# A hybrid decoder layer on one core: a new beginning, bias read in reverse, and another order of softmax, inverse and halves

## The chip, the core and the metric

The kernel runs on one core of a Trainium2 chip. The metric is device time in microseconds of one execution, the median of several. TensorE (PE) does matrix products, VectorE (DVE) and ScalarE (ACT) read and write SBUF and PSUM, GpSimd (POOL) works on SBUF, SyncE (SP) issues most DMAs. Engines have a queue each, run it in order, and wait for one another by semaphores.

## The reference

One layer over x of 512 tokens by 1024. All products are in float32.

```python
h = rmsnorm(x, attn_norm); proj = h @ w_in      # qa ka va qb kb vb zb bb ab gl
# (a) differential attention, 8 heads, two maps of width 64 each
qa = rmsnorm(qa, qnorm) * 64**-0.5; ka = rmsnorm(ka, knorm)
logits = qa . ka + bias_table[rel_bucket(q_pos - k_pos)], causal
w = softmax(logits)[0] - lam * softmax(logits)[1]
oa = rmsnorm(w @ va, subln) * (1 - lam_init)
# (b) gated delta rule, 8 heads, chunks of 64
qb, kb, vb = silu(causal_dwconv4(...)); qb, kb = l2norm(qb) * 128**-0.5, l2norm(kb)
beta = sigmoid(bb); g = -exp(a_log) * softplus(ab + dt_bias); g = cumsum in the chunk
A = I + strict_lower(beta k k^T decay)          # 64 x 64, solved for u and w
state scan: v_new = u - w @ state; o = (q e^g) @ state + intra @ v_new; state = ...
ob = rmsnorm(o, onorm) * silu(zb)
x += (sig(g0) * (oa @ w_br_a) + sig(g1) * (ob @ w_br_b)) @ w_out
# FFN 2 x 2816 with a causal conv of width 3, then the per-layer embedding
x += (silu(ug) * uv) @ w_down;  x += sigmoid(rmsnorm(x) @ w_ple_gate) * (p @ w_ple_proj)
```

## The kernel before

**Large products.** A weight matrix is cut into chunks of 128 columns (512 KB). SP loads a chunk into a raw buffer (`load`, four raw buffers in turn), POOL makes its high part by a cast to fp32r (`w_hi`) and its low part by a subtraction in four pieces (`w_lo`; together `both`), or ACT does the cast (`high`) and POOL the rest. A chunk's product is 8 k-steps of three matmuls of 512 columns: w_hi with x_hi, w_hi with x_lo, w_lo with x_hi (L567). A `Fill` holds the chunks that are due and hands them out in steps of three matmuls: `f.step(n)` puts n steps between other work on PE. How many steps stand between is written by hand (`STEPS`, tuples of numbers, named `before` and `scan` in `turn`).

**The beginning.** SP loads four x tiles (the constants after the first), then the chunk `ba`, whose first 16 columns are the two gates of (b), then the key chunks. ACT forms each tile's root mean square, DVE scales the tile, PE transposes it (L611, L620; six blocks wait in the banks `IN_BANKS`, two come after), ACT and DVE split it into hn_hi and hn_lo (`h_split`). PE transposes the parameters, multiplies the T5 table with a one-hot matrix into a line of 384 biases per head (the line product, L616), and runs the gate chunk as a whole chunk. The line goes to DRAM and comes back skewed as `slope`, one row shifted by one per partition; PE multiplies it with a flip matrix (L646), since the shift runs the wrong way, and DVE copies the result into `bias`. Key chunks 3 and 4 are issued behind this round trip. The gates go through a chain of DVE, ACT and PE to the cumulated decays, whose rows also go to DRAM and back (`key_rows`).

**Keys.** Each of eight key chunks gets a conv and silu (`conv`, `first_tap`, `finish_silu`), its 64x64 products (`key_products`), and on DVE the lower part (`lower`).

**Lead and turns.** `gather` transposes the diagonal 32-blocks of all heads so that 31 substitution steps (`substitute`, L1818 and L1820) can solve them at once on DVE. The lead (`lead_turn`) does head 0's attention beside them, and at its end DVE transposes back: once for `dd`, once for `li` (`turn_back`, L1825 and L1827). Turn h (`turn`) does the attention of head a = h + 1 beside the scan of head h. Attention of a head goes in four stages of 128 rows: `scores` on PE (L703), `maxima` on DVE (adds the bias, L1713), `softmax` on ACT, `combine` on DVE (`pr`, L1729 and L1730), `turn_w` on PE (transposes `pr`, L710), `keep_w` on ACT (copies it to `wT`, L1164). In turn 0 the 32-blocks are joined to blocks of 64 (`pair_low`, `pair_high`; ACT's `place_rows` and `pair_copy` before), in turns 0 to 3 to the 64-column halves of two heads each (`half_low` L790, `half_high`; ACT's `half_copy`, `half_take`). `ob_sum` and `ob_r` are the norm of the scan's output of the head before; `at_` and `qeg` (L1897, L1899) are what the scan multiplies with.

**After the turns.** mix_a and mix_b merge the branches, then the output product, FFN and PLE, each behind a norm (`norm_r`, `sum_low`); `first_two` overlaps the first chunks with the norm's sum. `low_a`, `low_b` and `low_ob` are low parts on DVE.

## Time and profile before

| what | value |
|---|---|
| runs shown | 1157.56, 1156.72, 1158.54 us |
| their median | 1157.56 us |
| the profiled execution's own time | 1157.37 us |
| its span, first to last instruction | 1155.6 us |
| mean granted clock of PE | 0.999 |
| loaded and written | 101.40 and 2.13 MB, mean 90 GB/s |
| chain that ended last, by engine | PE 41%, POOL 25%, issue 23%, DVE 8%, ACT 3%, DMA 1% |

The profile covers one execution; its span leaves out 1.8 us of the execution's own time. Busy time counts an instruction from its start to its end; matmuls overlap in part, so distances between starts say more than durations. "Idle before" is the engine's stop ahead of an instruction, put down to the semaphore that came last.

### The profile page before, as it was taken

Reading aid. Unit: us, or ns where it says so; the run is one execution under the profiler, and the core shown is the slowest. Engines: PE = TensorE matmul, PEld = TensorE weight load, DVE = VectorE, ACT = ScalarE, POOL = GpSimd, SP = SyncE. Lnnn points to the kernel's source line nnn. Section 1 sums busy time; section 2 is a strip of 40 time slices with the busy share of each in tenths; the row PEclk is TensorE's granted clock in tenths of the full one; section 3 lists DMA queues with packets and bytes.
Section 4 is the critical chain, followed back from the end, with each engine's and each line's share of the span. In section 5 each row is a group of like instructions: output and inputs, shape, how many; then the busy total and the mean of one; then the engine's idle time right before and its main releaser. Section 6 shows DMA issues by size and latency. Waiting matters only on the chain.

```text
span 1155.6 us, 16770 instructions
## 1 busy us (share of the span) xinstructions
PE 1121.9 (97%) x5498; PEld 898.1 (78%) x5498; DVE 659.6 (57%) x1043; ACT 550.9 (48%) x888; POOL 640.3 (55%) x769
## 2 busy tenths in 40 slices
PE   6999989999999999999999999999999999999998
PEld 4786667777777777667878888888888888888876
DVE  4567977767666776862213324576776515731644
ACT  4584657566565656551322124544444314433542
POOL 6476255646554564645456554576576744573452
PEclk9999999999999999999999999999999999999999
DMA  8255031331404123223223523233333432332223
GB/s 244 69 138 133 17 102 39 82 88 32 103 17 119 36 66 101 73 56 88 77 76 107 182 73 91 85 104 113 100 91 91 120 99 73 109 96 78 77 80 89
DMA packets 196636, 104.36 MB, mean 90 GB/s; under 512 B 3943, under 2 KB 195418, under 8 KB 196570
## 3 DMA queue, kind: packets, MB, share of 16 engines
q1 hardware_dynamic: 196188, 103.39, 32.1%
q8 instruction: 34, 0.56, 0.2%
q14 instruction: 33, 0.26, 0.1%
q10 hardware_dynamic: 381, 0.15, 0.0%
HBM read 101.40 MB, written 2.13 MB: 90 GB/s over the span
## 4 chain that ended last, share of the span: by engine, by line
PE 41%; POOL 25%; issue 23%; DVE 8%; ACT 3%; DMA 1%; POOLq 0%; SPq 0%; DVEq 0%; ACTq 0%
PE bank L567 30%; POOL w_lo L497 25%; PE bank L703 2%; PE bank L717 1%; DVE prod L1818 1%; DVE xs L1820 1%; PE bank L710 1%; PE bank L662 1%; DMA x_tok<-in_x 1%; PE bank L927 1%; DVE pr L1730 1%; DVE oa_lo L1986 0%; PE bank L914 0%; DVE pr L1729 0%; PE bank L924 0%
## 5 line engine op out<-in xcount | busy, mean ns | idle before, releaser
L497 POOL TENSOR_TENSOR w_lo<-w_raw,w_hi 128x256 fp32r<-128x256 f32 x692 | 556.5, 838 | 255.6 <-ACT w_hi L1080 249.8
L567 PE MATMUL bank<-hn_hi,w_hi 128*128 128x512 f32 x1000 | 407.7, 408 | 2.5 <-POOL w_lo L497 1.6
L567 PE MATMUL bank<-hn_hi,w_lo 128*128 128x512 f32 x1000 | 391.0, 391 | 0.0
L567 PE MATMUL bank<-hn_lo,w_hi 128*128 128x512 f32 x1000 | 390.4, 390 | 0.0
L567 PEld LDWEIGHTS bank<-hn_hi,w_hi 128*128 128x128 f32 x1000 | 189.0, 189 | 45.4 <-issue 10.6
L567 PEld LDWEIGHTS bank<-hn_hi,w_lo 128*128 128x128 f32 x1000 | 188.0, 188 | 40.3
L567 PEld LDWEIGHTS bank<-hn_lo,w_hi 128*128 128x128 f32 x1000 | 188.8, 189 | 34.2 <-issue 1.2
L512 POOL CAST w_hi<-w_raw 128x1024 fp32r<-128x1024 f32 x70 | 78.8, 1126 | 216.6 <-PE bank L567 125.6
L1080 ACT ACTIVATE w_hi<-w_raw 128x1024 fp32r<-128x1024 f32 x111 | 117.9, 1062 | 77.7 <-PE bank L567 69.8
L2111 DVE SCALAR_TENSOR_TENSOR u<-vr,pt,u 128x511 f32<-128x511 f32 x88 | 90.5, 1029 | 8.0 <-DVE u L2111 0.2
L567 PE MATMUL bank<-fa_hi,w_hi 128*128 128x512 f32 x176 | 68.5, 389 | 0.0
L567 PE MATMUL bank<-fa_lo,w_hi 128*128 128x512 f32 x176 | 68.5, 389 | 0.0
L567 PE MATMUL bank<-fa_hi,w_lo 128*128 128x512 f32 x176 | 68.5, 389 | 0.0
L2105 DVE TENSOR_TENSOR vr<-bank,rs 128x512 f32<-128x512 f32 x44 | 30.4, 692 | 64.9 <-PE bank L567 61.9
L1544 ACT ACTIVATE u<-vr,pt 128x512 f32<-128x512 f32 x44 | 35.9, 817 | 33.9 <-DVEq L2106 33.1
L1549 ACT ACTIVATE fa_hi<-tn 128x512 fp32r<-128x512 f32 x22 | 13.9, 633 | 67.7 <-DVE tn L2123 67.7
L2145 DVE TENSOR_TENSOR x<-x,bank 128x512 f32 x16 | 11.0, 688 | 61.2 <-PE bank L567 60.6
L1158 ACT ACTIVATE pr<-bank,ast 128x128 f32<-128x128 f32 (+3 forms) x64 | 33.9, 529 | 19.4 <-DVE ast L1718 15.9
L2041 DVE TENSOR_TENSOR sg<-sg,bank 128x512 f32<-128x512 f32 x8 | 5.5, 688 | 62.8 <-PE bank L567 62.8
L1494 ACT ACTIVATE sg<-bank 128x512 f32<-128x512 f32 x12 | 7.2, 599 | 66.3 <-PE bank L567 66.3
L567 PEld LDWEIGHTS bank<-fa_hi,w_lo 128*128 128x128 f32 x176 | 33.0, 188 | 6.9
L567 PEld LDWEIGHTS bank<-fa_hi,w_hi 128*128 128x128 f32 x176 | 33.0, 188 | 6.9
(313 smaller groups left out, 1645.0 us busy)
## 6 DMA issues: line engine op xcount, KB each, us to landing
w_raw<-in_w_in SPq DMA_DIRECT2D x73, 512.0 KB, 6.8
w_raw<-in_w_up SPq DMA_DIRECT2D x44, 512.0 KB, 3.7
w_raw<-in_w_down SPq DMA_DIRECT2D x16, 512.0 KB, 3.9
crow<-cum_rows_out SPq DMA_DIRECT2D x16, 256.0 KB, 5.8
w_raw<-in_w_br_a SPq DMA_DIRECT2D x8, 512.0 KB, 3.9
w_raw<-in_w_br_b SPq DMA_DIRECT2D x8, 512.0 KB, 3.9
w_raw<-in_w_out SPq DMA_DIRECT2D x8, 512.0 KB, 4.0
w_raw<-in_w_ple_gate SPq DMA_DIRECT2D x8, 512.0 KB, 4.1
```

The lines of the kernel that those rows point to most:

```text
L497: ins = pool.tensor_tensor(wlo[c.slot][:, ks, :], raw[c.slot][:, ks, :], whi[c.slot][:, ks, :].bitcast(F32), ALU.subtract)
L512: pool.tensor_copy(whi[c.slot][:, :, :], raw[c.slot][:, :, :]).then_inc(high_ready, 1)
L567: mm = pe.matmul(acc, w[c.slot][:, i, :], xx[:, x0 + i, :], start=(i == 0 and n == 0), stop=last)
L662: mm = pe.matmul(tiles(b)[:, t, :], key(h)[:, s], key(h)[:, s], start=True, stop=True)
L703: mm = pe.matmul(bank[3 + j][:, 0:(i + 1) * P], qa[s, i * P:(i + 1) * P], ka[s, 0:(i + 1) * P], start=True, stop=True)
L710: mm = pe.transpose(bank[3][:, t * P:(t + 1) * P], pr[0][:, t * P:(t + 1) * P], ident)
L1080: done(nc.scalar.activation(whi[c.slot][:, :, :], raw[c.slot][:, :, :], ACT.Copy), high_ready, c.number + 1)
L1158: done(nc.scalar.activation(pr[j][:, 0:w], bank[3 + j][:, 0:w], ACT.Exp, bias=ast[:, 2 + j:3 + j], scale=-1.0, accum_out=ast[:, 4 + j:5 + j]),
L1544: done(nc.scalar.activation(u[:, :], v[:, :], ACT.Identity, bias=col(PA_FBIAS + q * KF, f), scale=col(PA_TAP[2] + q * KF, f)), "u_made", 2 ...
L1549: done(nc.scalar.activation(fa_hi[:, 8 * FFN_HALF[part] + pair, :], tn[:, :], ACT.Copy), "fa_hi", f + 1)
L2105: done(V.tensor_tensor(v[:, :], bank[c.bank][:, :], rs[:, :], ALU.mult), bank_free[c.bank], c.uses + 1)
L2111: link(V.scalar_tensor_tensor(out=u[:, back:], in0=v[:, 0:T - back], scalar=col(PA_TAP[j] + q * KF, f), in1=u[:, back:], op0=ALU.mult, op1 ...
```

## The change

It has six parts.

1. *Beginning.* The constants lose the flip matrix and gain `pick`; they are loaded after the second x tile. Of the gate chunk only 16 columns are loaded, as rows of 64 bytes, and key chunk 0 right behind; POOL splits these 16 columns with two small instructions, high and low side by side in 32 columns, and PE forms the gates by 16 matmuls that alternate with the steps of key chunk 0; the transposition of the result multiplies with `pick`, which adds the two parts. Six products on zeros (`idle_product`) run ahead of and between the transpositions. DVE forms one of the four sums of squares, ACT roots two tiles at once. The line of biases is laid out so that one skewed load puts it into `bias` directly, in reversed order, and `maxima` reads it with step −1; the flip products, their copies and `slope` are gone, and keys 3 to 5 are not behind the round trip. The gate chain on DVE stands after the first conv; the line product stands inside the stream.
2. *Lead and turn 0.* The memset of xs and `gather` stand before prep(0,0); five substitution steps before prep(0,1); `turn_back` does one transposition and stands in turn 0 behind the first `maxima` of head 1; its second half (`turn_again`) follows after the first `combine`; `place_rows` follows after the first softmax stage; the pairs come later in turn 0.
3. *All turns.* ACT's `keep_w` of stage 0 before `ob_r`, DVE's `combine` of stage 0 before `at_` and `qeg`.
4. *Halves.* From turn 1 on the upper pass of one group and the lower pass of the next are issued in turn (`halves`).
5. *Last turn and mix.* Three steps instead of one before the last `ob_sum`; `low_b` in four portions instead of two.
6. *FFN and PLE.* `first_two` takes seven steps of the first chunk before the second; two gathers of the norm's sum come later; ACT's cast of PLE chunk 3 stands in front of the wait for the norm's sum.

```diff
+    c[:, C_PICK:C_HOT] = np.arange(P)[:, None] % 16 == np.arange(16)[None, :]
...
-                if t == 0:
-                    sp.dma_start(sq[:, :], consts[:, 0:C_HOT * P]).then_inc(sem("consts_in"), 16)
-            load(stream.ba.at(0), w_in0, COLS["ba"])
-            sp.dma_start(hot[:, :], consts[0:33, C_HOT * P:]).then_inc(sem("lines_in"), 16)
+                if t == 1:
+                    sp.dma_start(sq[:, :], consts[:, 0:C_HOT]).then_inc(sem("consts_in"), 16)
+            gate_cols = w_in0[:, COLS["ba"]:COLS["ba"] + 16].rearrange("(k p) n -> p k n", p=P)
+            sp.dma_start(raw[0][:, :, 0:16], gate_cols).then_inc(arrived[0], 16)
+            load(stream.keys.at(0), w_in0, COLS["kb"])
+            sp.dma_start(hot[:, :], consts[0:33, C_HOT:]).then_inc(sem("lines_in"), 16)
             sp.dma_start(tab[0:32, :], rel_bias).then_inc(sem("lines_in"), 16)
-            load(stream.keys.at(0), w_in0, COLS["kb"])
             sp.dma_start(lamr[:, :, :], lam_a[0].partition_broadcast(P)).then_inc(sem("small_in"), 16)
             sp.dma_start(alog[:, :], a_log_b[0].partition_broadcast(P)).then_inc(sem("small_in"), 16)
             sp.dma_start(dtb[:, :], dt_bias_b[0].partition_broadcast(P)).then_inc(sem("small_in"), 16)
-            for n in (1, 2):
+            for n in (1, 2, 3, 4):
...
             sp.wait_ge(sem("line_ready"), 1)
             sp.dma_start(dram_line, line[:, :]).then_inc(sem("line_out"), 16)
-            sp.wait_ge(sem("line_out"), 16)
-            skew = bass.AP(tensor=dram_line.tensor, offset=0, ap=[[1, P], [LINE, H], [1, 256]])
-            sp.dma_start(slope[:, :, :], skew).then_inc(sem("slope_in"), 16)
-            for n in (3, 4):
-                load(stream.keys.at(n), w_in0, COLS["kb"] + n * P)
+            load(stream.keys.at(5), w_in0, COLS["kb"] + 5 * P)
...
+            sp.wait_ge(sem("line_out"), 16)
+            skew = bass.AP(tensor=dram_line.tensor, offset=1, ap=[[1, P], [LINE, H], [1, 256]])
+            sp.dma_start(bias[:, :, :], skew).then_inc(sem("bias_in"), 16)
...
-            for c in [stream.ba.at(0)] + [stream.keys.at(n) for n in range(H)]:
-                both(c)
+            pool.wait_ge(arrived[0], 16)
+            pool.tensor_copy(whi[0][:, :, 0:16], raw[0][:, :, 0:16]).then_inc(high_ready, 1)
+            pool.wait_ge(high_ready, 1)
+            pool.tensor_tensor(whi[0][:, :, 16:32], raw[0][:, :, 0:16], whi[0][:, :, 0:16].bitcast(F32),
+                               ALU.subtract).then_inc(low_ready, 1)
+            for n in range(H):
+                both(stream.keys.at(n))
...
+            def idle_product():
+
+                pe.matmul(bank[1][:, :], wT[:, 0, 0:P], wT[:, 0, :], start=True, stop=True)
+
+            pe.wait_ge(sem("eps_set"), 5)
+            for n in range(5):
+                idle_product()
...
+            def gate_products(i):
+
+                pe.wait_ge(low_ready, 1)
+                pe.wait_ge(sem("h_split"), i + 1)
+                for n, xx in enumerate((hn_hi, hn_lo)):
+                    mm = pe.matmul(bank[0][0:32, :], whi[0][:, i, 0:32], xx[:, i, :],
+                                   start=(i == 0 and n == 0), stop=(i == KD - 1 and n == 1))
+                if i == KD - 1:
+                    mm.then_inc(product_ready, 1)
+
+            f = Fill(gemm(stream.keys.at(0), hn_hi, hn_lo, ready=("h_split", 0)))
+            for i in range(3):
+                gate_products(i)
+            for i in range(KD):
+                f.step(1)
+                if i + 3 < KD:
+                    gate_products(i + 3)
...
-            f.step(6)
+            pe.wait_ge(sem("lines_in"), 16 * 2)
+            pe.wait_ge(sem("eps_set"), 4)
+            pe.matmul(bank[6][0:H, 0:LINE], tab[:, :], hot[:, :], start=True, stop=True).then_inc(sem("line_mm"), 1)
+            f.step(5)
...
-            f.step(2)
-            pe.wait_ge(sem("slope_in"), 16)
-            pe.wait_ge(sem("line_ready"), 1)
-            for n in range(H // 2):
-                if n >= 2:
-                    pe.wait_ge(sem("bias_ready"), n - 1)
-                pe.matmul(bank[6 + n % 2][:, :], flip, slope[:, 2 * n:2 * n + 2, :].rearrange("p a b -> p (a b)"),
-                          start=True, stop=True).then_inc(sem("bias_mm"), 1)
-            f.step(4)
+            f.step(1)
...
+            def halves(g):
+
+                pe.wait_ge(sem("placed"), 6)
+                pe.wait_ge(sem("pairs"), 2)
+                pe.wait_ge(sem("inverse_ui"), g + 3)
+                pe.wait_ge(sem("ob_sum_read"), g)
+                for n in range(8):
+                    m = g * 8 + n
+                    at = slice(n * HEAD, (n + 1) * HEAD)
+                    if g < H // 2 - 1:
+                        low = pe.matmul(bank[(7, 5)[g % 2]][UP, at], lt6[LOW, m + 8, :], xf[LOW, m + 8, UP],
+                                        start=True, stop=True)
+                    high = pe.matmul(bank[(5, 7)[g % 2]][LOW, at], lt6[UP, m, :], xf[UP, m, UP], start=True, stop=True)
+                if g < H // 2 - 1:
+                    low.then_inc(sem("inverse_u"), 1)
+                high.then_inc(sem("inverse_x"), 1)
...
-                f.step(before[1] - 2 if h == 0 else before[1])
+                f.step(before[1])
                 if h > 0 and halves_ob(h - 1):
                     ob_sum(h - 1)
-                if h == 0:
-                    for g in range(2):
-                        pair_low(g)
-                        f.step(1)
...
+                    pair_low(0)
+                    f.step(1)
+                    pair_low(1)
+                    f.step(before[3] - 6)
...
-                if h < H // 2:
+                if h < 2:
                     half_low(h)
+                elif h < H // 2:
+                    halves(h)
...
-                if h < H // 2:
-                    half_high(h)
+                if h == 0:
+                    half_high(0)
+                if h == 1:
+                    halves(1)
...
-            f.step(1)
+            f.step(3)
...
+                one = Fill(gemm(c, hn_hi, hn_lo, ready=("n_split", stage * KD)))
                 f = Fill(gemm(then, x_hi, x_lo, k))
-                f.step(2)
+                one.step(KD - 1)
+                f.step(1)
...
+                if h == 0:
+                    place_rows()
+                if attention:
+                    keep_w(a, 0)
                 if h == 0:
                     pair_copy(0)
                     pair_copy(1)
-                if attention:
-                    keep_w(a, 0)
+                if h > 0:
+                    ob_r(h - 1)
...
+                    if h < 2:
                         half_copy(h)
+                    elif h < H // 2:
+                        if h + 1 < H // 2:
+                            half_copy(h + 1)
+                        half_take(h)
...
+                if stage == 1:
+                    high(stream.ple.at(3))
...
             def bias_of(h, near):
-                return bias[:, bass.ds(h, 1), 256 - near:256].rearrange("p a b -> p (a b)")
+                return bias[:, bass.ds(h, 1), near - 1::-1].rearrange("p a b -> p (a b)")
...
+            def turn_again():
+
                 done(V.transpose(li[:, :, :].rearrange("p n i -> p i n"), xs[:, :, :]), "turned_back", 2)
...
+                substitute(0, 5)
                 prep(0, 1)
-                substitute(0, 3)
                 maxima(0, 0)
-                substitute(3, 5)
+                substitute(5, 7)
                 combine(0, 0)
-                substitute(5, 8)
+                substitute(7, 8)
                 maxima(0, 1)
                 substitute(8, 10)
                 combine(0, 1)
...
                 steps(finish_silu(0, 0))
                 substitute(12, 13)
                 combine(0, 3)
-                substitute(13, 18)
+                substitute(13, 20)
                 prep(1, 0)
-                substitute(18, 24)
+                substitute(20, 27)
                 steps(finish_silu(0, 2))
                 attention_scale(0)
-                substitute(24, 28)
                 first_mask()
                 prep(1, 1)
-                substitute(28, 31)
-                turn_back()
+                substitute(27, 31)
...
+                if h == 0:
+                    turn_back()
                 if h > 0 and halves_ob(h - 1):
                     low_ob(h - 1)
+                if attention:
+                    combine(a, 0)
+                if h == 0:
+                    turn_again()
...
+                if not attention:
+                    low_a(range(5, 7))
                 dve.wait_ge(sem("eg"), h + 1)
                 done(V.tensor_tensor(flat(qeg), qb[:, :], flat(eg), ALU.mult), "qeg", h + 1)
...
+            link(V.memset(xs[:, :, :], 0.0))
+            gather()
             prep(0, 0)
-            gather()
             scale_rows()
+            dve.wait_ge(sem("bias_in"), 16)
...
-                if k in (5, 6):
-                    low_b(range(4 * k - 20, 4 * k - 16))
+                low_b(range(2 * k - 8, 2 * k - 6))
```

## Rows read from the trace of the kernel before

**Rows 1.** First part of the page: engine, busy us, share of the span, instructions.

```profile
PE 1121.9 (97%) x5498; PEld 898.1 (78%) x5498; DVE 659.6 (57%) x1043; ACT 550.9 (48%) x888; POOL 640.3 (55%) x769
```

**Rows 2.** Waits of PE: line, releaser: us in total, times, longest us.

```profile
PE bank L611 <- DVE x_tok L1623: 9.8, 3, 9.2
PE bank L710 <- DVE pr L1730: 9.3, 11, 2.5
PE bank L703 <- ACT wT L1164: 2.5, 5, 0.7
PE bank L567 <- POOL w_lo L497: 1.6, 1, 1.6
...
PE bank L567 <- DVE oa_lo L1986: 1.1, 1, 1.1
PE bank L567 <- DVE o_a L1993: 1.0, 1, 1.0
...
PE bank L739 <- DVE sqo L1972: 0.8, 1, 0.8
```

**Rows 3.** Busy time by stretch: PE, PEld, DVE, ACT, POOL, granted clock, DMA.

```profile
40.00:95.00 55.00, 55.00 (x273) 45.95 (x272) 33.28 (x56) 41.99 (x90) 32.25 (x39) 1.00 0.56 143
95.00:140.00 45.00, 40.98 (x182) 29.84 (x181) 41.57 (x83) 22.42 (x50) 22.64 (x27) 1.00 0.14 39
101.95:105.92 3.97, 3.92 (x19) 3.21 (x20) 3.76 (x6) 0.01 (x1) 3.77 (x5) 1.00 0.48 132
140.00:164.00 24.00, 21.09 (x213) 15.57 (x212) 20.82 (x45) 13.99 (x25) 7.75 (x9) 1.00 0.32 81
```

**Rows 4.** Timeline of PE, start: start, us, line, operation, [idle before].

```profile
19.43 0.78 PE L567 MATMUL bank<-hn_hi,w_hi 128*128 128x512 f32 x1
...
22.83 0.40 PE L567 MATMUL bank<-hn_hi,w_lo 128*128 128x512 f32 x1
23.06 0.39 PE L567 MATMUL bank<-hn_hi,w_hi 128*128 128x512 f32 x1
```

**Rows 5.** Timeline of PE, the bias products (x4 is two fp32 products).

```profile
35.82 1.88 PE L646 MATMUL bank<-slope,sq 128*128 128x512 f32 x4
...
39.64 0.79 PE L567 MATMUL bank<-hn_hi,w_hi 128*128 128x512 f32 x1
```

**Rows 6.** Timeline of POOL, its first split.

```profile
13.32 1.04 POOL L512 CAST w_hi<-w_raw 128x1024 fp32r<-128x1024 f32 x1 [9.06 <-DMA w_raw<-in_w_in]
14.44 3.10 POOL L497 TENSOR_TENSOR w_lo<-w_raw,w_hi 128x256 fp32r<-128x256 f32 x4
```

**Rows 7.** Timeline of PE, a wait in turn 0 and one in turn 1.

```profile
160.54 0.33 PE L710 MATMUL bank<-sq,pr 128*128 128x128 f32 x1 [2.07 <-DVE pr L1730]
...
266.87 0.70 PE L703 MATMUL bank<-ka,qa 64*128 64x256 f32 x4 [0.46 <-ACT wT L1164]
```

**Rows 8.** Timeline of DVE, lead and turn 0.

```profile
97.78 0.91 DVE L1802 MEMSET xs<- 128x1024 f32 x1 [0.28 <-DVE ksum L1801]
...
153.91 1.98 DVE L1827 STREAM_TRANSPOSE li<-xs 128x1024 f32<-128x1024 f32 x1
...
156.99 0.69 DVE L1897 TENSOR_TENSOR at_<-bank,dec 128x512 f32<-128x512 f32 x1
157.72 0.92 DVE L1899 TENSOR_TENSOR qeg<-qb,eg 128x512 f32<-128x512 f32 x1
...
162.31 0.76 DVE L1713 TENSOR_TENSOR bank<-bank,bias 128x256 f32<-128x256 f32 x2 [1.83 <-PE bank L703]
```

**Rows 9.** Timeline of ACT, turn 0.

```profile
153.97 2.15 ACT L1280 ACTIVATE o_a<-dd 32x1024 f32<-32x1024 f32 x2 [7.47 <-DVE dd L1825]
```

**Rows 10.** Timeline of PE, two small products and one pass of a half.

```profile
154.34 0.21 PE L761 MATMUL bank<-dd 32*32 32x32 f32 x1
154.34 0.21 PE L763 MATMUL bank<-dd 32*32 32x32 f32 x1
...
275.98 1.14 PE L790 MATMUL bank<-o_a,lt 64*64 64x64 f32 x16
```

More of the change, by code:

```diff
@@ L191, in const @@
             return sq[:, n * P:(n + 1) * P]
-        ident, flip, cum, half, ones, mask = map(const, range(6))
+        ident, cum, half, ones, mask = map(const, range(5))
+        pick = sq[:, C_PICK:C_HOT]
         LOW, UP = slice(0, HEAD), slice(HEAD, P)
@@ L613, in _ @@
                         mm.then_inc(sem("x_T"), 1)
-            pe.wait_ge(sem("lines_in"), 16 * 2)
-            pe.wait_ge(sem("eps_set"), 4)
-            pe.matmul(bank[6][0:H, 0:LINE], tab[:, :], hot[:, :], start=True, stop=True).then_inc(sem("line_mm"), 1)
+            idle_product()
             for c in range(len(IN_BANKS), KD):
@@ L621, in _ @@
                 mm.then_inc(sem("x_T"), 1)
-            run(gemm(stream.ba.at(0), hn_hi, hn_lo, ready=("h_split", 0)))
-            f = Fill(*[gemm(stream.keys.at(n), hn_hi, hn_lo) for n in range(H)],
+            def gate_products(i):
[13 more added lines that the diff above has]
+                    gate_products(i + 3)
+            f = Fill(*[gemm(stream.keys.at(n), hn_hi, hn_lo) for n in range(1, H)],
                      *[gemm(stream.first.at(n), hn_hi, hn_lo) for n in range(len(FIRST))])
@@ L993, in first_two @@
             def first_two(c, x_hi, x_lo, stage, then, k=KD):
-                run(gemm(c, hn_hi, hn_lo, ready=("n_split", stage * KD)))
+                one = Fill(gemm(c, hn_hi, hn_lo, ready=("n_split", stage * KD)))
                 f = Fill(gemm(then, x_hi, x_lo, k))
-                f.step(2)
+                one.step(KD - 1)
+                f.step(1)
+                one.rest()
+                f.step(1)
                 norm_sum(stage)
@@ L1100, in _ @@
             act.wait_ge(sem("eps_set"), 3)
[L1101 removed]
+            for n, (t, t0) in enumerate(((0, 0), (2, 1), (3, 3))):
                 act.wait_ge(sem(f"x_in{t}"), 16)
                 link(nc.scalar.activation(junk[:, :], x_tok[:, t, :], ACT.Square, accum_out=ss0[:, t:t + 1]))
[L1104 to L1105 removed]
+                if t == 2:
+                    act.wait_ge(sem("x_sq"), 1)
+                these = slice(t0, t + 1)
+                link(nc.scalar.activation(lnx[:, these], ss0[:, these], ACT.Ln, bias=sm[:, 28:29], scale=1.0 / D))
+                done(nc.scalar.activation(rs0[:, these], lnx[:, these], ACT.Exp, scale=-0.5), "x_r", n + 1)
             act.wait_ge(sem("pt_ready"), 1)
@@ L1456, in place @@
                 return lambda name: seg.at(names.index(name), h)
-            first_tap(0, 1, stream.keys.at(0))
+            gate_exps()
             for h in range(H):
@@ L1642, in _ @@
                      "h_split", c + 1)
-            def bias_copy(n):
-                dve.wait_ge(sem("bias_mm"), n + 1)
-                done(V.tensor_copy(bias[:, 2 * n:2 * n + 2, :].rearrange("p a b -> p (a b)"), bank[6 + n % 2][:, :]),
-                     "bias_ready", n + 1)
+            for n, m in enumerate((half, ones)):
+                done(V.tensor_copy(sums_r[:, n, :], m), "eps_set", 6 + n)
             dve.wait_ge(sem("small_in"), 16 * 3)
@@ L2001, in _ @@
             for h in range(H):
-                steps(conv(h, 1, stream.keys.at(h)))
-                if h == 0:
-                    for n in range(H // 2):
-                        bias_copy(n)
+                if h > 0:
+                    steps(conv(h, 1, stream.keys.at(h)))
                 if h > 1:
@@ L2082, in sum_low @@
             def sum_low(stage):
+                gather(stage, KD - 2)
                 gather(stage, KD - 1)
```

145 lines of the change are left out of this document (70 added, 75 removed).

## The prediction

> **What bounds the kernel now.** I read four views, from the whole to the part. The first part of the page [rows 1] says that TensorE (PE) is busy 1121.9 of 1155.6 us and no other engine above 57%. So the time is PE's own work plus about 33.7 us in which it stands still, and an edit counts only if it takes work from PE or shortens a stop of PE. The list of PE's waits [rows 2] names the stops: 9.8 us at the start for the normalised x tiles, then 9.3 us in eleven pieces for DVE's softmax row `pr` (L1730), 2.5 us in five pieces for ACT's copy `wT`, and single waits of 0.8 to 1.6 us. The table by stretches [rows 3] says where they lie. From 95 to 140 and from 140 to 164, which are the lead and turn 0, PE is busy 40.98 of 45 and 21.09 of 24 us and stands 6.9 us, while DVE is busy 41.57 and 20.82 us: there the substitution of 31 steps runs beside the softmax of heads 0 and 1, and DVE is the bound. From 40 to 95, the keys, PE has no gap at all and DVE is busy only 33.28 of 55 us. The last view is the timeline of single engines at the places that the change touches.
>
> **The parts.** The sum is made against the profiled execution's own 1157.37 us (span 1155.6 and 1.8 around it). The median of the runs shown is 1157.56, so 0.2 us go on top at the end.
>
> *A, the beginning.*
> - The gate product goes from 24 matmuls to 16. A 512-column matmul starts 0.23 us after the one before it once PE is warm (22.83 to 23.06 [rows 4]): 8 × 0.23 = −1.8. Nothing hides PE's own work.
> - The flip products go. They hold PE from 35.82 to 39.64, 3.8 us, a wait for the copies on DVE with them, and the matmul behind them lasts 0.79 where its fellow at 23.06 lasts 0.39 [rows 4, 5]: −4.2. The four copies on DVE and one of the two transfers go with them. The bias's single transfer is issued behind the last keys and is read first by the softmax after 102; it costs nothing unless it lands later than that.
> - The stream starts earlier. Its first matmul stands at 19.43 [rows 4], but POOL had the first split tile ready at 14.44 + 3.10 = 17.54 [rows 6]. That tile was the gate's; the gate now needs an eighth of it, so key chunk 0 takes POOL's place from 13.32 to 17.54, and the gate's own products can run before. −1.9 (0 if the split of x is late as well).
> - The idle products are to warm PE during the wait for x. The eight matmuls from 19.43 to 22.83 took 3.40 us where eight at 0.23 take 1.8 [rows 4]: 0.43 each against 0.23, the two levels of 1.2 and 2.4 GHz, with a granted clock of 1.00 in the stretches shown later. 1.6 us are to be had; what the transpositions in between do to the level no row shows, so −0.8, half of it (0 to −1.6).
> - The line product moves from the shadow of a wait into the running stream. An fp32 product of 512 columns took 0.94 (two in 1.88 [rows 5]), so 384 columns are about 0.7: +0.7.
> - PE has five stream steps instead of six before it needs the gates, whose chain on DVE now stands behind the first conv. One step is three matmuls: +0.7 (0 to 1.7; before, the list has no wait there).
>
> A together: −7.3 (about −3.5 to −9).
>
> Against A speaks a rule of the Trainium skill, "DMA: Bandwidth & Descriptors", section Specifications: a transfer runs at line rate from 512 bytes on, and below that it is read, modified and written. The gate's new load is 1024 runs of 64 bytes; no row here shows a load of that shape. By this rule the time would be that of the third rival below.
>
> *B, the lead and turn 0.* Of the 6.9 us [rows 3] the longest pieces are PE's waits for `pr`, 2.07 of them at 160.54 [rows 7]. How that one arises is read off DVE's timeline [rows 8]: behind the last substitution step DVE transposes xs twice (the second 1.98), adds the bias for stage 0, multiplies `at_` (L1897) and `qeg` (0.92 together with its start 0.73 behind `at_`), and only then forms the `pr` that PE waits for. The change takes the memset (0.91) and the gather (a transposition of the same 128x1024, 2.0) out of the stretch, to the keys' side, where DVE has 21.7 us free [rows 3]; and it puts the second transposition, `at_` and `qeg` (1.98 + 0.73 + 0.92 = 3.6) behind `combine`. So 6.5 us of DVE's work leave the path, nearly all of the 6.9 that PE stands.
> What is late next: scores(0,0) waits for five substitution steps ahead of prep(0,1) (the first three kept DVE busy 3.76 of 3.97 us [rows 3], beside POOL; five are about 5 us, against 3.5 us of stream that now cover them: 1.5). turn_w(1,0) still waits for the first transposition and the bias (1.1 beyond its steps). ACT's place_rows, 2.15 [rows 9], stands ahead of keep_w and so of scores(1,1) (0.3 beyond). vb_T waits for `at_` behind the second transposition (1.0), turn_w(1,2) for the rest of the queue (0.7). Together 4.6, an estimate that sets those durations against 0.7 us for each stream step between. The waits cost a little more than they show, since the matmuls behind each start slowly (0.4 in A's second point; here a quarter of that for each of the larger ones, 1.2 in all with the small ones the list leaves out). −6.9 − 1.2 + 4.6 = −3.5. Bounds: 0 if every us comes back, −8.1 if none does.
>
> *C, the order in turns 1 to 6.* ACT's keep_w goes ahead of ob_r, DVE's combine ahead of `at_` and `qeg`. In turn 1 PE stands 0.46 before scores at 266.87 for `wT` [rows 7]; the five such pieces are 2.5 [rows 2], the waits for `pr` of these turns some 2.2 more (what the lead leaves of 9.3). But ACT's work between the ob sum and the next softmax stage is the same in either order, so what is saved at stage 0 is late at stage 1. I take a small loss, +0.7, about one instruction's start in each of six turns; bounds −4.7 (all of it goes) and +1.5.
>
> *D, the halves.* A pass of eight products takes 1.14 [rows 10]. Issued in turn to different row groups, two passes may share that time: two such products of `pair_low` start at 154.34 both [rows 10]. Six passes of turns 1 to 3 become four: 2 × 1.1 = −2.2 (0 if groups of 64 rows do not overlap as those of 32 do; −2.3).
>
> *E, the last turn and the mix.* Waits of 1.1 (`oa_lo`), 0.8 (`sqo`) and 1.0 (`o_a`) [rows 2]. Two more steps, 1.4 us, cover the 0.8 (−0.9 with the slow start behind it); low_a(5,6) ahead of `qeg` gains about 0.7 of the 1.1; low_b spread over four mixes ends the 1.0 (−1.1). −2.7 (−1.5 to −3.2).
>
> *F, FFN and PLE.* ACT's cast of PLE chunk 3 moves ahead of a wait, so that POOL's subtract is no longer the 1.6 that PE waits for [rows 2]; the cast now delays the root behind it a little: −1.3 (−0.5 to −1.8). For the new orders in first_two and the gathers the list has no wait of PE: 0.
>
> **Sum**: −7.3 − 3.5 + 0.7 − 2.2 − 2.7 − 1.3 = −16.3, so 1141.1, and 1141.3 on the median's scale.
>
> **Rivals.**
> 1. *The lead gains nothing.* DVE is the bound there and loses little work; each wait taken away shows up at the next product. For it: only 3.2 us of DVE are free from 140 to 164 [rows 3]. Against it: 2.9 us really go to the keys' side. Then B is 0: 1144.8.
> 2. *The stops in the turns really go.* If stage 1 has slack, C is −4.0: 1136.6. For it: the 0.46 at 266.87 hangs on `wT` alone. Against it: ACT's equal chain.
> 3. *The gate's load is slow.* If its small runs push key chunk 0's cast back by 1.7 to 3.4 us (a half to most of the 4.2 that a chunk takes on POOL [rows 6]), the stream starts as late as before or later: 1143.0 to 1144.7.
> 4. *The other side: the reversed bias is slow on DVE.* L1713 adds it at 0.76 us for a pair of 256 columns [rows 8]; now it is read with step −1, which no row shows. It stands between scores and `pr` in each stage of a head. If it takes three times as long, 1.5 more per stage and, beyond what the steps cover, 2.3 per head, seven heads lose 16 us and the gain is gone; at four times, 24 us: 1165. Nothing in the trace speaks for it.
> 5. *It does nothing.* The keys' rows still go round through DRAM, and the stream, started earlier, waits for them by as much as A and B give: about 1156. Against it: PE has no gap in the keys now [rows 3].
>
> **How the numbers follow.** Forecast 0.45, rival 1 0.25, rival 2 0.12, rival 3 0.12, rival 4 0.04, rival 5 0.02. A measurement here can tell 0.2%, 2.3 us. All but the last two are faster by more: faster 0.94, same 0.02, slower 0.04. The predicted time is 1141.3. All bounds at their best give 1128, all at their worst 1154; they will not fall together, and the range takes in rivals 1 to 3 with a margin: 1134 to 1150.
>
> **What would show it.** In the list of waits: `pr` falls from 9.3 to about 6, `oa_lo`, `sqo`, `o_a` and `w_lo` to under 0.5 each; `wT` goes or turns into `pr`, which is C's sign. In the timeline: first stream matmul at 17 to 18, spacing 0.23 at once; a wait of about 1.5 before the lead's first scores. By stretches: lead and turn 0 with some 3.5 us less of PE's idle. L1713 at 0.76 a pair, or rival 4 is on. The prediction is wrong if key chunk 0's cast starts after 15, if the keys get gaps, or if the lead's idle stays.

## The result, and the profile after

The changed kernel takes 1150.3 us, the median of five runs from 1149.39 to 1152.58; the kernel before took 1156.8 in the same comparison, and the ratio is 0.9942 with a 95% interval from 0.9929 to 0.9954. It is faster, by 6.5 us where 16 were forecast, and lies 0.3 us above the range. The profiled execution took 1149.39 us, its span 1147.4 where before had 1155.6 [rows 1]. Of all executions below one, of the run with the halves undone, took 1397.4 us at a granted clock of 0.75 and is left out of its ratio.

The first part of the page of the kernel after, and below it its list of PE's waits (line, releaser: total, times, longest):

```profile
PE 1120.4 (98%) x5498; PEld 893.5 (78%) x5498; DVE 657.8 (57%) x1042; ACT 549.0 (48%) x884; POOL 633.6 (55%) x766
```

```profile
PE bank L734 <- DVE pr L1767: 5.5, 9, 1.4
PE bank L727 <- DVE ka L1720: 4.7, 2, 4.5
...
PE bank L575 <- POOL w_lo L500: 2.3, 2, 1.9
...
PE bank L575 <- DVE oa_lo L2027: 1.1, 2, 0.8
PE bank L575 <- DVE o_a L2034: 1.0, 1, 1.0
PE bank L727 <- ACT wT L1217: 0.6, 1, 0.6
```

Against [rows 2] the waits for `pr` fell from 9.3 to 5.5 and those for `wT` from 2.5 to 0.6, but a wait of 4.5 for `ka` is new, and POOL's `w_lo` holds PE up for 1.9 at another place. PE's busy time fell by only 1.5 us, although the flip's products and a third of the gate's are gone.

Where the 8 us of the span came from is read by setting the same product of both kernels side by side (start in the timeline of PE, us):

| up to | before | after | difference | this stretch | forecast |
|---|---|---|---|---|---|
| first norm product of head 0, end of the keys (A) | 91.81 | 84.92 | −6.89 | −6.9 | −7.3 |
| first product of pair_high, turn 0 (B) | 165.48 | 160.55 | −4.93 | +2.0 | −3.5 |
| last stage of scores, turn 6 (C and D) | 483.81 | 475.15 | −8.66 | −3.7 | −1.5 |
| the mix, same stream product (E) | 549.18 | 539.48 | −9.70 | −1.0 | −2.7 |
| the end of the FFN, same stream product | 1092.44 | 1085.27 | −7.17 | +2.5 | 0 |
| first transposition behind the last product of PLE (F) | 1148.82 | 1140.70 | −8.12 | −1.0 | −1.3 |

This is one pair of profiles, and the start varies: the end of the keys lies between 84.5 and 85.9 in the thirteen profiles, this one and those below, that have the new beginning whole (85.3 in the mean), and between 89.9 and 91.8 in the four with the old one (90.8). Four rows are off by more than 1.5 us: B, C with D (better than forecast), E, and the stretch of mix, output and FFN, where nothing was forecast. The busy times by stretch (PE, PEld, DVE, ACT, POOL, granted clock, DMA) of the kernel after show the second row:

```profile
40.00:95.00 55.00, 53.94 (x261) 44.21 (x259) 39.09 (x64) 44.09 (x94) 35.75 (x42) 1.00 0.71 171
95.00:140.00 45.00, 41.54 (x177) 30.51 (x178) 37.99 (x85) 23.87 (x50) 14.40 (x19) 0.96 0.16 41
140.00:164.00 24.00, 19.98 (x312) 15.06 (x312) 16.54 (x32) 11.38 (x23) 11.86 (x15) 1.00 0.24 61
```

PE stands 1.1 us in the first stretch, where it had no gap [rows 3], 3.5 in the second and 4.0 in the third, 8.5 in all, and the clock in the second is 0.96. In the last two alone it is 7.5 where it was 6.9: the lead's idle time stayed, which the prediction had named as a sign of being wrong. The start, on PE's timeline, does what was forecast: products follow at 0.23 us from the first one on.

```profile
16.88 0.48 PE L641 MATMUL bank<-hn_hi,w_hi 128*32 128x512 f32 x1
...
18.34 0.40 PE L575 MATMUL bank<-hn_hi,w_hi 128*128 128x512 f32 x1
18.57 0.40 PE L575 MATMUL bank<-hn_lo,w_hi 128*128 128x512 f32 x1
```

PE's timeline in the lead, ahead of and behind the first scores:

```profile
98.46 0.49 PE L727 MATMUL bank<-ka,qa 64*128 64x128 f32 x4 [4.46 <-DVE ka L1720]
...
99.90 0.63 PE L575 MATMUL bank<-hn_hi,w_lo 128*128 128x512 f32 x1
100.33 0.63 PE L575 MATMUL bank<-hn_hi,w_hi 128*128 128x512 f32 x1
...
102.64 0.39 PE L575 MATMUL bank<-hn_hi,w_hi 128*128 128x512 f32 x1
102.87 0.39 PE L575 MATMUL bank<-hn_lo,w_hi 128*128 128x512 f32 x1
```

PE stands for 4.46 us, and then runs at 0.43 us per product until 102.4: the lower of the two levels seen in [rows 4]. That costs 1.4 more. DVE's timeline says what came first:

```profile
91.40 0.61 DVE L1854 TENSOR_TENSOR prod<-li,xs 128x31 f32<-128x31 f32 x1
...
96.91 0.70 DVE L1856 TENSOR_TENSOR xs<-xs,prod 128x135 f32<-128x135 f32 x1
97.65 0.75 DVE L1720 SCALAR_TENSOR_TENSOR ka<-ka_raw,pt,sqr 128x512 f32<-128x512 f32 x1
...
139.82 0.30 DVE L1856 TENSOR_TENSOR xs<-xs,prod 128x135 f32<-128x135 f32 x1
...
153.39 0.76 DVE L1750 TENSOR_TENSOR bank<-bank,bias 128x256 f32<-128x256 f32 x2
```

Five substitution steps fill 6.2 us ahead of the preparation that PE waits for. An instruction of a step on 135 elements takes 0.70 while POOL splits, and 0.30 at 139.82 while POOL rests. Four of DVE's instructions here start right behind the four pieces of a split, one behind each (94.63, 95.46, 96.17 and 96.91 against 94.57, 95.25, 95.97 and 96.69). By the lengths that the same instructions have later, with POOL at rest, the five steps would take about 2.8 us (an estimate). The last line is the reversed bias: 0.76 for the pair, as in [rows 8], so rival 4 is out. POOL's timeline, at the start and in turn 0:

```profile
13.12 1.33 POOL L515 CAST w_hi<-w_raw 128x1024 fp32r<-128x1024 f32 x1 [0.32 <-DMA w_raw<-in_w_in]
...
151.78 2.47 POOL L536 COPY o_a<-li 32x1024 f32<-32x1024 f32 x2 [28.72 <-DVE li L1866]
154.31 1.04 POOL L515 CAST w_hi<-w_raw 128x1024 fp32r<-128x1024 f32 x1
155.43 2.77 POOL L500 TENSOR_TENSOR w_lo<-w_raw,w_hi 128x256 fp32r<-128x256 f32 x4
```

Key chunk 0 is cast at 13.12, so the gate's small runs held nothing up and rival 3 is out. The 64 KB of the gate took 8.7 us from issue to landing, where the loads of 512 KB beside them took 6.9 in the median; but POOL had them at 11.97, 4.9 us ahead of the first product. The Trainium skill's rule ("DMA: Bandwidth & Descriptors", Specifications) about transfers below 512 bytes had no price in the kernel's time here. In turn 0 POOL waits 28.7 us for the second transposition, copies, and only then splits the chunk for which PE waits 1.9 us at 158.25.

### The profile page after: what moved, and what is told of

Its sections match the earlier page's. It is cut to its first block, busy times and chain, and to the rows that moved or that the text cites. A ratio compares the mean times of both kernels' runs of the same rounds, so it can differ in the third digit from the quotient of the medians.

```text
span 1147.4 us, 16753 instructions
## 1 busy us (share of the span) xinstructions
PE 1120.4 (98%) x5498; PEld 893.5 (78%) x5498; DVE 657.8 (57%) x1042; ACT 549.0 (48%) x884; POOL 633.6 (55%) x766
## 4 chain that ended last, share of the span: by engine, by line
PE 39%; POOL 25%; issue 23%; DVE 7%; ACT 5%; DMA 1%; POOLq 0%; SPq 0%; DVEq 0%; ACTq 0%
PE bank L575 28%; POOL w_lo L500 25%; PE bank L727 1%; PE bank L741 1%; DVE xs L1856 1%; ACT pr L1211 1%; PE bank L734 1%; DVE prod L1854 1%; DVE pr L1767 1%; PE bank L686 1%; PE bank L971 1%; DMA x_tok<-in_x 1%; DVE pr L1766 1%; PE bank L968 0%; DVE oa_lo L2027 0%
## 5 line engine op out<-in xcount | busy, mean ns | idle before, releaser
L500 POOL TENSOR_TENSOR w_lo<-w_raw,w_hi 128x256 fp32r<-128x256 f32 x688 | 550.6, 833 | 256.5 <-ACT w_hi L1127 251.0
L1217 ACT ACTIVATE wT<-bank 128x128 f32<-128x128 f32 (+3 forms) x32 | 14.0, 438 | 59.6 <-PE bank L734 59.6
```

What stands on the lines that cost most here:

```text
L500: ins = pool.tensor_tensor(wlo[c.slot][:, ks, :], raw[c.slot][:, ks, :], whi[c.slot][:, ks, :].bitcast(F32), ALU.subtract)
L1217: done(nc.scalar.activation(wT[:, 0:i + 1, i * P:(i + 1) * P], tiles(3)[:, 0:i + 1, :], ACT.Copy), "a_wT", h * 4 + (i + 1))
```

## The experiments

All are edits of the changed kernel, unless said otherwise; "the gap" is an unused tile behind the constants `sq`. Ratios are against the kernel before, run in the same session. The changed kernel itself came to 0.9942 in one session and to 0.9962 in another, so a difference of 0.002 between two edits is not told by their times; there the traces are read.

**Addresses.** The loss from mix to FFN is no wait: the list has none there. The tiles behind `sq` lie 448 bytes per partition lower than before, and from the mix on every large product but those on `hn_hi` and `hn_lo` streams from one of them.

```diff
         sq = sb("sq", [P, C_HOT])
+        sb("gap", [P, 112])
```

> The changed kernel with 448 unused bytes per partition behind the constants, so that every tile behind them lies where it lay before the change; no instruction differs. Theory: the matmuls of the mix, the output product, the FFN's down projection and PLE lost 2.4 us because their moving operands begin at other addresses (three matmuls of the down projection took 0.687 us instead of 0.680). Then they are back at 0.680 and the time falls by about 2.4 us, to 1147.9. Rival: the slower pace has another cause (the clock, other traffic); then nothing moves by more than 0.5 us.

1149.62 us (0.9920 of before, 0.9907 to 0.9933). The groups of the FFN's down projection in the lists by line (busy, mean ns of one), first of the kernel after, then with the gap:

```profile
L575 PE MATMUL bank<-fa_hi,w_hi 128*128 128x512 f32 x176 | 69.3, 394 | 0.0
```

```profile
L576 PE MATMUL bank<-fa_hi,w_hi 128*128 128x512 f32 x176 | 68.5, 389 | 0.0
```

From the mix to the end of the FFN (the products of the table above) this run gains 2.5 us on the changed kernel; three products of the down projection are at 0.680 us again, from start to start, in the mean of the group, where the changed kernel has 0.687. The theory holds for the pace. The profiled execution as a whole gained nothing (1149.91 us), since the clock fell for 6.8 us in the lead, not 3.4, and for 3.4 in turn 0.

```diff
+        sb("gap", [P, 16])
```

> The changed kernel with 64 unused bytes per partition behind the constants, where the first run with a gap had 448. Theory: the slower matmuls come from tiles that begin at an odd multiple of 64 bytes; 64 bytes more are as good as 448, and three matmuls of the down projection are back at 0.680 us (2.6 us less after the turns). Rival: what counts is another distance, such as the place before the change; then they stay at 0.687.

64 bytes: 1155.45 us, and slower products, not faster: 0.700 us for three, and 3.9 us lost on the changed kernel from the mix to the FFN's end. My idea, an odd multiple of 64 bytes, fell.

```profile
L576 PE MATMUL bank<-fa_hi,w_hi 128*128 128x512 f32 x176 | 69.5, 395 | 0.0
```

```diff
         sq = sb("sq", [P, C_HOT * P])
+        sb("gap", [P, 16])
```

> The kernel before with 64 unused bytes per partition behind the constants; nothing else differs. Theory: it gets the slower matmuls of the changed kernel, 0.687 us for three in the down projection, and about 2.6 us more. Rival: unchanged within 0.5 us, and the pace belongs to something else in the change.

The kernel before with the same 64 bytes: 1161.23 us, 1.0035 of itself without them (1.0022 to 1.0048), with the pace of the changed kernel.

```profile
L568 PE MATMUL bank<-fa_hi,w_hi 128*128 128x512 f32 x176 | 69.4, 394 | 0.0
```

The same with `[P, 64]` and `[P, 128]`:

> The kernel before with 256 unused bytes per partition behind the constants. If the pace goes by the distance modulo 512 bytes (0: 0.680 us for three matmuls of the down projection, 64: 0.687, 128: 0.700), 256 bytes are off the mark too: above 0.685, 2 to 8 us slower. If it goes by the parity of 256 bytes or of 128, they are at 0.680 and the time stays.

1158.35 us, 1.0008 (0.9999 to 1.0018), and the old pace:

```profile
L568 PE MATMUL bank<-fa_hi,w_hi 128*128 128x512 f32 x176 | 68.5, 389 | 0.0
```

> The kernel before with 512 unused bytes per partition behind the constants. With a period of 512 bytes or a part of it: 0.680 and the time unchanged within 1 us. If any shift from the place before costs: above 0.685 and 2 us or more slower.

1157.44 us, 0.9998, the old pace too. All seven kernels fit a period of 256 bytes: shifts of 0, 256 and 512 give 0.680; 64, and −448 which is 64, give 0.687; −384, which is 128, gives 0.700. 192 was not tried.

**The lead and turn 0.** Part B with the old order of the lead (place_rows and the pairs as before too):

```diff
-                substitute(0, 5)
                 prep(0, 1)
+                substitute(0, 3)
...
+                turn_back()
+                turn_again()
...
+            prep(0, 0)
+            gather()
             link(V.memset(xs[:, :, :], 0.0))
-            gather()
-            prep(0, 0)
```

> The changed kernel with part B undone: gather, memset, the lead's order, both transpositions at the lead's end, the pairs and place_rows in turn 0 stand as before the change. Theory: B lost time (from the end of the keys to the first product of pair_high PE lost 2.0 us against the kernel before, instead of the 3.5 gained by the prediction): then the time falls by 1.5 to 3.5 us, and the waits for pr of 2 to 3 us in the lead are back. Rival: B gains as predicted and something else in the lead was lost; then the time rises by about 3 us.

1149.61 us, 0.9928 (0.9915 to 0.9941); the interval overlaps that of the changed kernel. Because addresses and clock disturbed it, it ran again with the gap, beside the changed kernel on one chip:

> The changed kernel with the gap of 448 bytes and with part B undone (the old lead and turn 0). Against the run with the gap alone (1149.6): the same within 1 us if B does nothing, as the trace of the first run with the old lead has it; 2 us less if B loses; 3.5 us more if it gains what was forecast.

> The changed kernel once more, beside the old lead on the same chip. Its time should be that of the first comparison, 0.994 of the kernel before; the run with the gap and the old lead is then 2.6 us faster by the addresses alone if B does nothing.

1147.72 (0.9913) against 1154.42 (0.9962): 6.7 us in the medians, 5.7 by the ratios, of which 2.5 are the addresses; B loses 3 to 4 us here. Against the run with the gap alone (0.9920, in another session) the old lead is only 0.0007 better, and the intervals overlap. So that B gained nothing is shown, and how much it lost, by time, is not. PE's waits with the gap and the old lead, and the stretch behind the longest of those for `pr`, with a granted clock of 0.50:

```profile
PE bank L735 <- DVE pr L1768: 10.2, 11, 2.1
...
PE bank L728 <- DVE ka L1721: 2.4, 2, 1.6
```

```profile
152.80:156.20 3.40, 3.40 (x11) 2.00 (x12) 0.41 (x2) 2.72 (x5) 3.32 (x5) 0.50 0.06 9
```

The old lead has its waits for `pr` back, none over 2.1. The clock fell behind the longest of them, for 3.4 us, and in the run without the gap for 6.8 us behind a wait of 2.8 for `ka` and for 3.4 in turn 0; in the changed kernel's second profile it was down for 6.8 and 3.4 us. From the end of the keys to the first scores of turn 1 the old lead takes 117.2 and 117.5 us in its two profiles, the changed kernel 118.0 and 121.5, and the kernel before 116.1 (117.4 to 117.6 in its three shifted versions, where the clock fell twice and in the profile shown not at all). Between the profiles with 3.4 us of falls in each B loses 0.8, between those with 10.2 us it loses 4.0. Even the old lead waits 1.6 for the first scores, which the kernel before did not. Probably that is because the key products stand two steps later in the stream and DVE follows them: 30 stream products lie between the end of the keys and these scores, 36 before. It wasn't tried by itself.

One substitution step, not five, ahead of prep(0,1), then 2, 1, 3 and 3:

```diff
-                substitute(0, 5)
+                substitute(0, 1)
                 prep(0, 1)
+                substitute(1, 3)
                 maxima(0, 0)
```

> The changed kernel with one substitution step instead of five ahead of the second preparation of head 0; the other steps are spread over the lead. Theory: the five steps cost the 4.5 us that PE waits ahead of the first scores and the 1.6 us of low clock behind it, and DVE has the 3 us of idle time later in the lead to catch up; then the first scores start 4.5 us earlier and the time falls by 3 to 5 us. Rival: DVE sets the end of the lead, PE only waits later (for pr in the lead or for the transposed blocks in turn 0), and less than 1.5 us are gained.

1149.87 us, 0.9930 (0.9917 to 0.9943). The first scores start 4.6 us earlier, then `pr` takes it back (9.3 in the list where the changed kernel has 5.5), and behind turn 0 0.6 us are left. The rival was right.

POOL's copies one chunk later:

```diff
-                    if h == 0 and n == 0:
+                    if h == 0 and n == 1:
                         pool.wait_ge(sem("turned_back"), 2)
...
```

> The changed kernel with POOL's two copies of the transposed blocks one chunk later, behind the split of the second chunk of turn 0. Theory: these copies wait for the second transposition and hold up the split that PE waits for (1.89 us for w_lo in turn 0); then this wait goes and the time falls by 1.9 us. Rival: PE runs into the next wait in turn 0 (pr or at_) and gets back less than 0.5 us.

1152.94 us, 0.9954 (0.9941 to 0.9967): not faster. PE's waits in this run:

```profile
PE bank L727 <- DVE ka L1720: 7.0, 2, 4.5
...
PE bank L575 <- POOL w_lo L500: 0.4, 1, 0.4
```

`w_lo` is in time, but the split now runs beside DVE's substitution, and the second `ka`, for head 1, is 2.5 us late. POOL's 28.7 us of rest had been DVE's quiet. So the split was tried later, behind the first transposition, and the copies behind it:

```diff
+                    if h == 0 and n == 1:
+                        pool.wait_ge(sem("turned_back"), 1)
                     both(stream.heads[h].at(n))
-                    if h == 0 and n == 0:
+                    if h == 0 and n == 1:
...
```

> The changed kernel with POOL splitting the second chunk of turn 0 as soon as the first transposition is done, and its two copies behind it. Theory: POOL's split next to the substitution on DVE is what cost 2.5 us for ka in the run with the copies one chunk later; begun after the substitution it costs DVE little, and the 1.9 us wait for w_lo goes: 1 to 2 us less than the changed kernel. Rival: the split slows the second transposition, at_ and the second stage of head 1 by as much, and the gain is below 0.5 us.

1153.09 us, 0.9965 (0.9953 to 0.9977), no gain. PE's waits:

```profile
PE bank L736 <- DVE pr L1769: 6.6, 9, 1.9
...
PE bank L911 <- DVE at_ L1942: 1.2, 1, 1.2
```

The split beside the second transposition makes `pr` and `at_` late by about what `w_lo` gained (the longest wait for `pr` here is in turn 0), and the clock fell behind these two for 10.2 us.

**The idle products**, taken out:

```diff
-            for n in range(5):
-                idle_product()
...
-            idle_product()
...
```

> The changed kernel without the six products on zeros (which compute nothing that is used). Theory: these products are why the stream runs at 0.23 us per matmul from its first one on; without them about eight matmuls run at 0.43 and the transpositions ahead are slower too: 1.6 to 2.5 us more. Rival: the transpositions alone, or the gate products, would do it, and the time stays within 0.4 us.

1155.96 us, 0.9975 (0.9966 to 0.9985). PE's timeline at the start:

```profile
8.88 1.51 PE L623 MATMUL bank<-sq,x_tok 128*128 128x128 f32 x6 [8.88 <-DVE x_tok L1687]
...
15.22 0.88 PE L623 MATMUL bank<-sq,x_tok 128*128 128x128 f32 x6 [0.68 <-DVE x_tok L1687]
...
18.84 0.78 PE L637 MATMUL bank<-hn_hi,w_hi 128*32 128x512 f32 x1
19.41 0.63 PE L637 MATMUL bank<-hn_lo,w_hi 128*32 128x512 f32 x1
19.84 0.63 PE L637 MATMUL bank<-hn_hi,w_hi 128*32 128x512 f32 x1
```

The gate's products start 1.96 us later and are 2.8 us behind after four of them. At the end of the keys this run is 2.8 us behind the changed kernel's first profile and 1.9 behind its second, so the idle products are worth 1.9 to 2.8 at the start. Transpositions alone brought the clock up here too, from 14.2 on (six take 0.88 us at 15.22), but behind the stops that follow it fell again from 17.6 to 21.1. The ratio is 0.0033 above the changed kernel's, 3.8 us (0.0013, 1.5 us, above its second); in this profile the clock fell for 10.2 us in turn 0.

**Halves and turns.** Each pass alone again:

```diff
-                if h < 2:
+                if h < H // 2:
                     half_low(h)
-                elif h < H // 2:
-                    halves(h)
...
```

> The changed kernel with each pass of the halves by itself again (part D undone). Theory: two row groups share a pass's time, and turns 2 and 3 are 1.25 us longer each: 2.5 us more. Rival: the products of the two groups go one behind the other and the gain in turns 2 and 3 comes from a wait that went: within 0.5 us.

1156.54 us, 0.9981 (0.9970 to 0.9993). Turns 2 and 3, from first scores to first scores, lose 1.3 and 1.2 against the changed kernel's trace, as expected; the rest of the loss is the clock again, 0.77 granted from 140 to 170.

```profile
150.40:155.90 5.50, 3.55 (x70) 2.18 (x70) 5.26 (x9) 2.39 (x3) 2.21 (x2) 1.00 0.00 0
155.90:169.60 13.70, 13.32 (x191) 9.95 (x185) 4.01 (x8) 7.79 (x15) 13.31 (x18) 0.50 0.31 83
```

Here no long stop stands ahead of the fall. PE waited 0.84, 0.57 and 0.54 us from 150.4 on, and the clock fell amid the 32x32 products of `pair_low`, for 13.7 us.

```diff
-                if attention:
+                if h == 0:
                     keep_w(a, 0)
-                if h == 0:
                     pair_copy(0)
                     pair_copy(1)
                 if h > 0:
                     ob_r(h - 1)
+                if h > 0 and attention:
+                    keep_w(a, 0)
...
```

> The changed kernel with ob_r ahead of keep_w on ACT and combine behind qeg on DVE in turns 1 to 6 (part C undone there). Theory: the change gave back 0.35 us in each of the turns 2 to 6, since stage 0 no longer waits and stage 1 waits 0.65: 1.2 us more, with the waits for wT of 0.4 to 0.7 back and the waits for pr in stage 1 gone. The prediction's rival reading: C costs 0.7, and undoing it makes the kernel 0.7 us faster.

With combine behind qeg there as well: 1155.25 us, 0.9973 (0.9960 to 0.9986). By time that is 0.0011 to 0.0031 above the changed kernel's two ratios and decides nothing. In the trace the turns lose 1.7 us from the first scores of turn 1 to the last of turn 6, more than the 1.2 expected, and the waits for `wT` are back:

```profile
PE bank L727 <- ACT wT L1217: 3.3, 6, 0.7
```

**A better version.** With the gap, and the steps spread more thinly than in the first try (1 ahead of prep(0,1), then 1, 1, 2, 3, 3, 2):

> The changed kernel with the gap of 448 bytes and with the substitution steps spread thinly: one ahead of the second preparation, one or two ahead of each maximum and each combination of head 0, the rest later. Theory: PE's long stop ahead of the first scores (4.5 us) goes and no stop of over 1 us takes its place in the lead, so the clock doesn't fall there either: 2 to 4 us less than the run with the gap alone. Rival: DVE's work sets the end of the lead whatever the order, and it comes back as waits for ka, pr or w_lo in turn 0: less than 1 us.

1144.44 us, 0.9887 (0.9869 to 0.9904); the four runs lie between 1143.74 and 1148.5. In the profiled one, 1148.5, the clock of the stretch from 140 to 164 was 0.82: it fell for 10.2 us from within the wait of 1.9 for `w_lo` on. Next, POOL's copies behind the second chunk as well:

```diff
+                    if h == 0 and n == 1:
+                        pool.wait_ge(sem("turned_back"), 2)
                     both(stream.heads[h].at(n))
-                    if h == 0 and n == 0:
-                        pool.wait_ge(sem("turned_back"), 2)
+                    if h == 0 and n == 1:
...
```

> As the run before, and POOL splits the second chunk of turn 0 when the second transposition is done, its two copies behind it. Theory: w_lo is there 2.5 us earlier, the 1.9 us wait for it and the low clock behind it go: 2 to 4 us less than the run before. Rival: the split runs beside DVE's at_, qeg and the second stage of head 1 and makes these late, as where it began one transposition earlier: nothing gained, or 1 to 2 us lost.

1144.49 us, 0.9888 (0.9870 to 0.9906), four runs within 1 us. Stretches and waits of this version:

```profile
95.00:140.00 45.00, 42.73 (x189) 31.27 (x189) 41.43 (x91) 24.22 (x51) 15.59 (x20) 1.00 0.24 62
140.00:164.00 24.00, 21.39 (x336) 16.00 (x335) 16.56 (x32) 13.22 (x26) 13.81 (x17) 1.00 0.18 50
```

```profile
PE bank L736 <- DVE pr L1769: 9.4, 12, 1.8
...
PE bank L577 <- POOL w_lo L501: 0.4, 1, 0.4
```

No wait for `ka` above 0.7, none for `w_lo` above 0.4, the clock at 1.00 in both stretches. It beats the kernel before by 12.8 us, and the changed one by 0.0054 of ratio, some 6 us, of which 2.5 are the addresses. Against the run before it the median did not move, and three of that run's four executions were as fast as these. So it is not shown that the later copies gain anything; that no fall of the clock is in this profile may be chance.

## Why the prediction was right or wrong

- **A** was right: −6.9 for −7.3 in this pair of profiles, −5.5 in the means, with the clock at the higher level from the first product, the halving of that term too cautious (the idle products are worth 1.9 to 2.8) and the wait for the gates smaller than forecast (0.2). What the sum missed is that two more steps of stream ahead of the key products are two steps less between the last key and the first scores; that this makes the 1.6 and 2.8 us of new waiting for `ka` of the old lead on the new beginning is argued, not shown.
- **B** is the step that failed, by 5.5 us. The waits named did go, and "what is late next" was mis-sized at its first item: five steps ahead of the preparation cost 4.5, not 1.5. I had set five steps at 5 us and gave them 3.5 us of cover; they took 6.2 beside POOL, the preparation itself 0.75 more, and PE had only 2.6 us of stream left when they began. The list missed POOL's copies: they wait for the second transposition as well, with the split behind them (1.9). And the slow starts behind waits, 1.2 in the sum for all of the lead, came to 1.4 behind the one stop of 4.5 us, and to 3 to 4 in other executions. Rival 1, that DVE sets the lead, was the nearest: even it was too kind.
- **C** had the wrong sign: −1.2 against before, and undoing it costs 1.7. The stop did move to stage 1, as said, where PE now waits 0.5 to 0.9 for `pr` in turns 1 to 5; but it replaces two stops, for `pr` and for `wT`, and I had priced it above both.
- **D** was right: −2.5 for −2.2.
- **E**: the wait for `sqo` went (0.9). The one for `o_a` was misread: it stands at 1.0 with low_b spread, as PE waits for its own last product to be read out of the bank, and DVE had been idle. The one for `oa_lo` split into 0.3 and 0.8; the later piece stands behind `qeg` and `kdec` in DVE's queue.
- **F** was right: −1.0 to −1.2 for −1.3.
- **Not in the sum**: +2.5 from the addresses. The change shrinks `sq` by 448 bytes, and I took the layout to cost nothing without naming it. Without these 2.5 the time would have been some 1147.8, inside the range; B would have been as wrong.

The terms as they came, with B and the addresses at zero, are −6.9 − 3.7 − 1.0 − 1.0 = −12.6, 1144.8 from 1157.4; the better version measures 1144.5. That these lie so close is partly luck, for its profile divides otherwise: −5.9 to the end of the keys, −1.6 to the first scores of turn 1, −4.3 from there into the mix and −1.1 behind it. What decides in a single execution whether the clock falls behind a stop of 1.9 us stays open: the changed kernel's first profile and the one with 64 bytes show no fall there, six others do, with the halves undone it fell with no long stop ahead, and the changed kernel's runs spread from 1149.4 to 1155.3.

## What to carry to other kernels

When work is put ahead of a preparation that PE waits for, its length counts as it is beside POOL's split, not alone; and every queue that waits for the moved work, POOL's copies among them, belongs in the list of what is late next. A stop of PE of 4.5 us was always paid twice here, once as a wait and once as clock, one of 1.9 mostly; the better version's twelve waits for `pr`, none over 1.8, cost no clock in its profile, though the run before it shows a fall of 3.4 us behind one of them. When a tile in front of the others changes its size, compare the mean of a steady product group before and after: 5 ns in the mean duration (2.3 ns from start to start) were 2.5 us here.

## What the runs showed of the hardware that was not expected

The pace of products went by where the streamed operand lies: shifted by 0, 256 or 512 bytes three products take 0.680 us, by 64 bytes 0.687, by 128 bytes 0.700, with the same instructions. No wait shows it. Products on `hn_hi` and `hn_lo`, which like `w_hi` and `w_lo` lie in front of the shifted tiles, kept their pace.

POOL's split slows DVE's substitution: 0.70 us for 135 elements beside the split, 0.30 without it. POOL's pieces hardly change, 0.72 to 0.77 beside the five steps and 0.72 to 0.74 with DVE at rest.

PE's clock fell behind a stop of 4.5 to 5.0 us in each of the nine profiles that had one, behind the 1.9 us stop for `w_lo` in turn 0 in six of eight, behind stops of 2.1 and 2.5 us in three shifted versions of the kernel before but not in the profile shown of it, and once, with the halves undone, with no stop over 0.84 in the 50 us ahead of it.
